# Moving two fill steps of a recurrent mixer's levels behind the level's second set of products

## The chip, the cores and the metric

The kernel runs on one core of a Trainium2 chip. The metric is the time of one execution on the device in microseconds (us), the median of several runs; lower is better. PE is TensorE (the matrix engine; PEld is its weight load), DVE is VectorE, ACT is ScalarE, POOL is GpSimd, SP is SyncE, which issues most transfers.

## The reference

One layer of a hybrid decoder on 16 meta tokens and 512 tokens of 1024 channels, all in float32: an input projection, three mixers side by side (RWKV-7 time mixing, stick-breaking attention, forgetting attention), gates, an output projection, and a mixture of experts. The part that matters here is the RWKV-7 mixer, a recurrence per head over time, with states of 64x64:

```python
def step(S, inp):
    r_t, w_t, k_t, v_t, kk_t, a_t = inp
    sa = jnp.einsum('bhvk,bhk->bhv', S, -kk_t)
    S = (S * w_t[:, :, None, :]
         + sa[..., None] * (kk_t * a_t)[:, :, None, :]
         + v_t[..., None] * k_t[:, :, None, :])
    return S, jnp.einsum('bhvk,bhk->bhv', S, r_t)
...
y = hybrid_mixer(n, ...)      # n @ w_in, three mixers, gates, w_out
h = h + y
h = h + hierarchical_moe(rms_norm(h, norm2_g), ...)
```

## The kernel before

**Chunks and levels.** The recurrence is cut into 8 chunks of 64 tokens (`NCH`, `CH`). Within a chunk it needs the inverse of a triangular 64x64 matrix. The six heads are worked in three pairs (`p` = 0, 1, 2, `RC` = 3). Each pair builds its inverses by doubling, in five levels (`lv` = 1 to 5): the inverse of blocks of twice the size comes from that of the blocks before.

**What a level does.** PE makes a first set of products (L1666: the product H into PSUM bank 5, and beside it one that is needed later, into bank 7; 32 + 32 matmuls, in the trace 64 records for each because a float32 matmul leaves two) and signals `H_psum`. ACT copies H to SBUF (L821) and signals `H_ready`; at levels 2 and 4 it also copies bank 7 (L823), and then it takes out the groups of the input projection that are complete (`groups_out`, L728 to L741). PE waits for `H_ready` (L1673) and makes the second set (L1674 to L1677, signal `G_psum`). DVE merges its results into the two inverses by masked copies (L1118, L1119), the second of which signals `T_ready`, for which the first set of the next level waits (L1665). At levels 1, 3 and 5 DVE also takes bank 7 out (L1115), before it waits for `G_psum`. In the code all small products go through one helper, so the trace has them under L1629.

**Fill.** PE would stand still while ACT and DVE work, so the input projection's attention columns (28 groups and a tail, 8 steps each, `qkv_products`; a step is one matmul of 128 rows by 264, 320 or 325 columns, two records of L1538 or L1543; the tail's step is four small ones side by side, L1535) are cut in steps that are put between: `fill_qkv(n)` issues the next n steps of one generator. The counts are fixed by hand: `TURN_FILL` = 5 ahead of a pair's first level, 2 between a level's two sets, `LEVEL_FILL` = 3 behind the second set, `W_FILL` and `AFFINE_FILL` at a pair's end. In six levels (`NORM_AT`: pair 1 levels 3 to 5, pair 2 levels 1 to 3) two head sums of the attention's norm (`norm_sums`, L1645, 4 records of 264 columns) stand between the two sets in place of the 2 steps. `level_fill(p, lv)` (L324) is the level's total, 3 or 5; ACT reckons with it which groups are complete at each place. The steps end with pair 2 level 4, so that the two steps asked for at pair 2 level 5 are none, and the gate products (`fill`, L1561) follow there.

**What sets the order.** Each engine runs its own instructions in the order in which they are written; between engines only semaphores hold. PE takes weight loads and matmuls in that order, so a wait of PE holds back all fill behind it.

Of the kernel before, what the change touches and what calls it, by code (L numbers as in the profile page):

```python
# [62 lines left out]
LEVEL_FILL = 3  # L63
# [42 lines left out]
def hybrid_layer(nc, x, meta, g1, w_in, mu, w_up, w0, a_up, a0, k_k, k_a, r_k, ln_g, ln_b, f_b, q_g, k_g,  # L106
# [4 lines left out]
    with ExitStack() as ctx:  # L111
# [5 lines left out]
        def sem(name):  # L117
            if name not in sems:
                sems[name] = ctx.enter_context(nc.semaphore(name))
            return sems[name]  # L120
# [185 lines left out]
        for i, (_, cols) in enumerate(pieces):  # L306
            landed.append((landed[i - RING] if RING <= i < N_HOME else 0) + 16 * len(cols))
# [16 lines left out]
        level_fill = lambda p, lv: (0 if (p, lv) in NORM_AT else 2) + LEVEL_FILL  # L324

        pe_order = [(("meta", k_), n_) for k_, n_ in META_FILL]
        for p_ in range(RC):
# [3 lines left out]
            pe_order += [(("w", p_), W_FILL), (("affine", p_), AFFINE_FILL)]  # L331
        last_fill = [k_ for k_, _ in pe_order].index(("H", RC - 1, 5))
        HEAD_FILL = STEPS - sum(n_ for _, n_ in pe_order[:last_fill])
        issued, filled = {}, HEAD_FILL
        for key, n_ in pe_order:
# [37 lines left out]
        def _(sp):  # L373
# [123 lines left out]
            for _, i, second in sorted(ins_ + outs_):  # L497
                if second:
                    sp.wait_ge(sem("down_psum"), PLAN[i][2])
                    expert_out(i)  # L500
                else:
                    sp.wait_ge(sem("gu_psum"), PLAN[i][2])
                    expert_in(i)
# [929 lines left out]
        def _(pe):  # L1433
# [115 lines left out]
            def fill_qkv(count):  # L1549
                for _ in range(count):  # L1550
                    next(qkv_steps, None)
# [15 lines left out]
            def fill(count):  # L1567
                for _ in range(count):
                    next(gate_steps, None)
# [61 lines left out]
            def side_by_side(*products):  # L1631

                for c in range(NCH):
                    for one in products:
                        for q in range(2):
                            ins = product(one[0], q, c, *one[1:])
                return ins
            idq = lambda r, c: ident2[r, :]

            def norm_sums(m):  # L1640
                pe.wait_ge(sem("fsq_ready"), m + 1)
                if m >= 1:
                    pe.wait_ge(sem("fms_ready"), m)
                for hf in range(2):
                    ins = mm(ps[:, hf, 0:HALF], head_ones[:], tmp_shift[:, 0, hf * HALF:(hf + 1) * HALF], start=True, stop=True)  # L1645
                ins.then_inc(sem("norm_psum"), 1)
            for p in range(RC):
                cm = lambda z: (lambda r, c: z[r, p, META + c * CH:META + (c + 1) * CH])
                um = lambda z: (lambda r, c: z[r, c, :])
                vsrc = lambda r, c: U[r, 6 + p, 1 + META + c * CH:1 + META + (c + 1) * CH]  # L1650
                Tm, NTm, W1, W2, RKT, RBT = Ts[p], NTs[p], W1s[p], W2s[p], RKTs[p], RBTs[p]
                BtT, KtT, VT = (body(z, p) for z in (Bt, Kt, At))
                if p == 0:
                    pe.wait_ge(sem("T_ready"), 4)
                side_by_side((7, cm(At), cm(Bt), 0, 0), (0, cm(Bt), cm(At), 0, 1)).then_inc(sem("n_psum"), 1)
                if p >= 1:
                    pe.wait_ge(sem("affine_ready"), 3 * p)
                    pe.wait_ge(sem("y0_ready"), p)
                side_by_side((4, cm(Bt), cm(At), 0, 0), (6, cm(At), idq, 0, 1)).then_inc(sem("nt_psum"), 1)
                fill_qkv(TURN_FILL)  # L1660
                extra = ((cm(Kt), cm(At)), (vsrc, lambda r, c: centre2[r, :]), (cm(Kt), cm(Rt)), (cm(Kt), idq), (cm(Bt), cm(Rt)))
                for lv in range(1, 6):
                    if lv >= 2:
                        pe.wait_ge(sem("x_out"), 3 + 6 * p + lv - 1)
                    pe.wait_ge(sem("T_ready"), 4 + 6 * p + lv)  # L1665
                    side_by_side((5, um(NTm), um(Tm), 0, 1), (7, *extra[lv - 1], 0, 0)).then_inc(sem("H_psum"), 1)  # L1666
                    if (p, lv) in NORM_AT:
                        norm_sums(NORM_AT.index((p, lv)))
                    else:
                        fill_qkv(2)  # L1670
                    if lv == 1:
                        pe.wait_ge(sem("at_ready"), p + 1)
                    pe.wait_ge(sem("H_ready"), 3 + 5 * p + lv)  # L1673
                    if lv < 5:  # L1674
                        side_by_side((6, um(TTm), um(Hm), 1, 0), (4, um(Hm), um(TTm), 1, 1)).then_inc(sem("G_psum"), 1)
                    else:
                        side_by_side((6, um(AKT), um(VT), 0, 1), (4, um(Hm), um(TTm), 1, 1)).then_inc(sem("G_psum"), 1)  # L1677
                    if (p, lv) == (RC - 1, 5):
                        pe.wait_ge(sem("fill_out"), NF)
                        fill(LEVEL_FILL)  # L1680
                    fill_qkv(LEVEL_FILL)
                pe.wait_ge(sem("T_ready"), 4 + 6 * p + 6)
                pe.wait_ge(sem("x_out"), 3 + 6 * p + 5)
                side_by_side((5, um(TTm), um(AtT), 1, 0), (7, cm(Bt), idq, 0, 0)).then_inc(sem("w1_psum"), 1)
                pe.wait_ge(sem("akv_ready"), p + 2)
                if p >= 1:
                    pe.wait_ge(sem("fms_ready"), 3 * p)
                side_by_side((0, um(TTm), um(Hm), 1, 0), (1, um(KtT), um(VT), 0, 0, "first")).then_inc(sem("w2_psum"), 1)
                more = fill if p == RC - 1 else fill_qkv
                more(W_FILL)  # L1690
                pe.wait_ge(sem("w1_ready"), p + 1)
                pe.wait_ge(sem("w2_ready"), p + 2)
                pe.wait_ge(sem("x_out"), 3 + 6 * p + 6)
                side_by_side((4, um(W1), um(BtT), 0, 0), (6, um(VT), um(RKT), 0, 1, "first"))
                side_by_side((5, um(W1), um(RBT), 0, 0), (6, um(W2), um(RBT), 0, 1, "then")).then_inc(sem("q_psum"), 1)
                side_by_side((1, um(BtT), um(W2), 0, 0, "then")).then_inc(sem("d_psum"), 1)
                more(AFFINE_FILL)
# [316 lines left out]
```

## Time and profile before

| | us |
|---|---|
| median of 3 runs | 813.61 |
| lowest and highest | 813.19, 816.47 |
| the profiled execution: whole time | 812.5 |
| the profiled execution: span of its instructions | 810.7 |

All rows are of the profiled execution, and times in them are us from its span's start. The three pairs' levels lie from 173.6 to 280.0. In the timeline a row is a run of like instructions; x64 is a set of products, x4 and x6 are two and three steps of fill. A matmul's end is modelled, so intervals are best taken from start to start.

### The profile page before, as it was taken

To read this page: it belongs to the slowest core of one execution; us is meant where nothing else is said; L and a number is where in the kernel's file an instruction comes from. 1 tells how busy PE (TensorE), PEld (TensorE's weight loads), DVE (VectorE), ACT (ScalarE), POOL (GpSimd) and SP (SyncE) were. 2 spreads that over 40 slices of the span, in tenths; PEclk is the share of its full clock that TensorE was granted. 3 is DMA by queue.
4 is the path that set the end of the run, shared out by engine and by line. 5 is a ranking of instruction groups with operands and counts; after the bars stand their busy time and mean duration, and the time that the engine had idled before them with its cause. 6 is when DMAs were issued, how large, how long until landed. Compare 5 with 4: busy or idle time off the path is not lost.

```text
span 810.7 us, 16955 instructions
## 1 busy us (share of the span) xinstructions
PE 789.3 (97%) x7312; PEld 464.6 (57%) x7312; DVE 289.6 (36%) x547; ACT 205.9 (25%) x408; POOL 101.0 (12%) x213
## 2 busy tenths in 40 slices
PE   9999999999999899899999999999999999999994
PEld 8888888877777554455555555544444563333331
DVE  5333940033333334554544243245311443122112
ACT  4224301122253312433342122540033301011000
POOL 8850000000020100222100000000000011221211
PEclk9999999999999999999999999999999999999998
DMA  7511316200000010528112130455561389999972
GB/s 206 126 52 53 104 53 185 76 3 3 3 5 3 3 29 27 129 54 223 52 53 53 53 78 1 173 155 165 229 263 52 113 298 401 403 384 386 387 272 85
DMA packets 76154, 109.29 MB, mean 135 GB/s; under 512 B 17035, under 2 KB 61211, under 8 KB 71984
## 3 DMA queue, kind: packets, MB, share of 16 engines
q1 hardware_dynamic: 71456, 93.22, 33.7%
q0 software_dynamic: 4624, 14.99, 6.3%
q8 instruction: 58, 0.95, 0.5%
q14 instruction: 16, 0.13, 0.0%
HBM read 99.79 MB, written 10.50 MB: 136 GB/s over the span
## 4 chain that ended last, share of the span: by engine, by line
PE 92%; DMA 4%; DVE 2%; issue 1%; ACT 0%; POOL 0%; SPq 0%; POOLq 0%; DVEq 0%; ACTq 0%
PE ps L1561 21%; PE ps L1455 9%; PE ps L1538 9%; PE ps L1916 9%; PE ps L1849 7%; PE ps L1629 7%; PE ps L1798 6%; PE ps L1543 5%; PE ps L1942 4%; DMA arena<-in_moe_w_up 4%; PE ps L1734 2%; PE ps L1781 2%; PE ps L1439 1%; PE ps L1765 1%; PE ps L1805 1%; PE ps L1885 1%
## 5 line engine op out<-in xcount | busy, mean ns | idle before, releaser
L1561 PE MATMUL ps<-arena 128*128 128x512 f32 x304 | 141.1, 605 | 0.0
L1561 PEld LDWEIGHTS ps<-arena 128*128 128x128 f32 x304 | 54.3, 189 | 58.9 <-issue 58.0
L1916 PE MATMUL ps<-arena 128*32 128x512 f32 x624 | 84.7, 591 | 1.7 <-DMA arena<-in_moe_w_up 1.2
L1455 PE MATMUL ps<-arena 128*128 128x264 f32 x320 | 72.7, 386 | 0.0
L1455 PEld LDWEIGHTS ps<-arena 128*128 128x128 f32 x320 | 60.0, 189 | 11.5 <-ACT arena L762 0.7
L1629 PEld LDWEIGHTS ps<-arena 64*64 64x64 f32 x2784 | 51.6, 134 | 20.3 <-issue 15.0
L1538 PE MATMUL ps<-arena,h 128*128 128x264 f32 x256 | 61.3, 391 | 0.0
L1629 PE MATMUL ps<-arena 64*64 64x64 f32 x2784 | 56.9, 220 | 4.1 <-DVE arena L1119 2.1
L1849 PE MATMUL ps<-arena 128*128 128x512 f32 x128 | 56.0, 594 | 0.0
L1916 PEld LDWEIGHTS ps<-arena 128*32 128x32 f32 x624 | 24.3, 108 | 49.2 <-issue 49.2
L1538 PEld LDWEIGHTS ps<-arena,h 128*128 128x128 f32 x256 | 47.3, 189 | 8.5
L1798 PE MATMUL ps<-yT_all,arena 128*128 128x512 f32 x112 | 50.1, 599 | 0.0
L1942 PE MATMUL ps<-arena 128*32 128x512 f32 x384 | 43.7, 595 | 1.3 <-issue 0.6
L1344 DVE TENSOR_TENSOR arena<-ps,chan 128x512 f32<-128x512 f32 x24 | 15.6, 687 | 74.9 <-PE ps L1903 74.3
L1543 PE MATMUL ps<-arena 128*128 128x320 f32 (+1 forms) x128 | 40.4, 451 | 0.0
L1849 PEld LDWEIGHTS ps<-arena 128*128 128x128 f32 x128 | 23.8, 189 | 28.9 <-issue 28.9
L1211 DVE COPY arena<-ps 128x128 f32<-128x128 f32 (+3 forms) x20 | 9.8, 492 | 82.0 <-PE ps L1769 82.0
L621 POOL DMA_INDIRECT arena<-n_rows,idx x11 | 10.8, 982 | 225.1 <-DVE idx L1328 222.0
L1561 PE MATMUL ps<-arena,yT_all 128*128 128x512 f32 x80 | 38.0, 608 | 0.4 <-ACT arena L741 0.4
L1798 PEld LDWEIGHTS ps<-yT_all,arena 128*128 128x128 f32 x112 | 20.7, 190 | 25.7 <-issue 24.0
L1916 PE MATMUL ps<-yT_all,arena 128*32 128x512 f32 x144 | 35.2, 593 | 0.0
L945 ACT ACTIVATE arena<-ps 128x256 f32<-128x256 f32 x12 | 4.6, 384 | 99.1 <-PE ps L1929 99.1
(339 smaller groups left out, 975.7 us busy)
## 6 DMA issues: line engine op xcount, KB each, us to landing
arena<-in_moe_w_down SPq DMA_DIRECT2D x32, 512.0 KB, 15.3
arena<-in_moe_w_gate SPq DMA_DIRECT2D x13, 1024.0 KB, 12.2
arena<-in_moe_w_up SPq DMA_DIRECT2D x13, 1024.0 KB, 16.0
arena<-in_w_in SPq DMA_DIRECT2D x19, 512.0 KB, 3.9
arena<-in_w_in SPq DMA_DIRECT2D x5, 1024.0 KB, 5.9
h<-in_x SPq DMA_DIRECT2D x8, 512.0 KB, 5.9
arena<-in_w_out SPq DMA_DIRECT2D x1, 4096.0 KB, 13.1
h<-in_w_in SPq DMA_DIRECT2D x3, 1024.0 KB, 5.4
```

The source lines that it names most:

```text
L1344: v.tensor_tensor(xgT[:, s, 4 * k:4 * k + 4, :], ps[:, k, :].rearrange("p (c n) -> p c n", c=4), g2p[:, 4 * k:4 * k + 4].rearrange("p (c a ...
L1455: ins = mm(ps[:, 2 * (n % 2) + hf, 0:HALF], w[:, c, j * P:(j + 1) * P], nT[:, c, hf * HALF:(hf + 1) * HALF], start=(c == 0), stop=(c == DC ...
L1538: ins = mm(ps[:, b, 0:HALF], w[:, c, (j % 2) * P:(j % 2 + 1) * P], nT[:, c, k * HALF:(k + 1) * HALF], start=(c == 0), stop=(c == DC - 1))
L1543: ins = mm(ps[0:r, b, 0:nw], nT[:, c, k0:k0 + r], w[:, c, 0:nw], start=(c == 0), stop=(c == DC - 1))
L1561: ins = mm(ps[:, gate_bank(n), :], weights_of_gate(n)[:, c, :], nT[:, c, META:L], start=(c == 0), stop=(c == DC - 1))
L1629: return mm(ps[half(q ^ f_out), bank, c * CH:(c + 1) * CH], lhs(r, c), rhs(r, c), start=start, stop=part != "first", skip_group_check=part ...
L1734: ins = mm(psf[:, o + k0:o + k1], QK[q64, cq, qs], QK[q64, ck, k0:k1], start=True, stop=True)
L1781: ins = mm(o, V[:, k, v0:v0 + HD], pT[:, u % 2, j, k, :], start=(k == 0), stop=False, skip_group_check=True)
L1798: ins = mm(ps[:, bank(b), :], wpr[dc % 2][:, 3 * b + c, :], yT[b][:, c, :], start=(c == 0), stop=(b == 0 and c == 2), skip_group_check=(b ...
L1849: ins = mm(ps[:, out_bank(t, k), :], merged[:, c, t * P:(t + 1) * P], wout[:, c, k * 512:(k + 1) * 512], start=(c == 0), stop=(c == DC - 1))
L1916: ins = mm(ps[rs, bank, :].rearrange("p (h n) -> p h n", h=2), xgT[:, s, c, rs], w1[ws][:, :, c, :], start=(c == 0), stop=(c == DC - 1))
L1942: ins = mm(ps[rs, 4 + k, :], hT[:, s, c, rs], w2[ws][c][:, 512 * k:512 * k + 512], start=(c == 0), stop=(c == 1))
```

## The change

In a level that has no norm sums the 2 steps between the two sets go, and `level_fill(p, lv)` steps, which are 5 there, stand behind the second set. In the six levels with norm sums it stays 3. The number of steps and their order among themselves stay, and nothing changes on ACT, DVE, POOL or SP.

```diff
                     side_by_side((5, um(NTm), um(Tm), 0, 1), (7, *extra[lv - 1], 0, 0)).then_inc(sem("H_psum"), 1)
                     if (p, lv) in NORM_AT:
                         norm_sums(NORM_AT.index((p, lv)))
-                    else:
-                        fill_qkv(2)
                     if lv == 1:
                         pe.wait_ge(sem("at_ready"), p + 1)
                     pe.wait_ge(sem("H_ready"), 3 + 5 * p + lv)
...
                     if (p, lv) == (RC - 1, 5):
                         pe.wait_ge(sem("fill_out"), NF)
                         fill(LEVEL_FILL)
-                    fill_qkv(LEVEL_FILL)
+                    fill_qkv(level_fill(p, lv))
```

PE's order in pair 0 level 3 (here x32 is 32 matmuls, and x2, x3 and x5 are steps of fill; `waits` names the semaphores of a row's first instruction). Before:

```order
L1629 MATMUL ps<-arena 64x64 [waits T_ready,x_out]
L1629 MATMUL ps<-arena 64x64 x31
L1543 MATMUL ps<-arena 128x320 [waits fill_out,late0]
L1543 MATMUL ps<-arena 128x320
L1629 MATMUL ps<-arena 64x64 [waits H_ready]
L1629 MATMUL ps<-arena 64x64 x31
L1543 MATMUL ps<-arena 128x320 x3
```

and after:

```order
L1629 MATMUL ps<-arena 64x64 [waits T_ready,x_out]
L1629 MATMUL ps<-arena 64x64 x31
L1629 MATMUL ps<-arena 64x64 [waits H_ready]
L1629 MATMUL ps<-arena 64x64 x31
L1543 MATMUL ps<-arena 128x320 [waits fill_out,late0]
L1543 MATMUL ps<-arena 128x320 x4
```

The wait for `H_ready` now comes right behind the first set, and all five steps stand in one stretch behind the second.

PE's order in pair 2 level 4, the last with steps of the projection; here the steps are the tail's, and what moves is the second set of products, to ahead of the tail's steps:

```order
+L1629 MATMUL ps<-arena 64x64 x32
 L1535 MATMUL ps<-arena 16x160 x3
 L1535 MATMUL ps<-arena 16x165
 L1535 MATMUL ps<-arena 16x160 x3
 L1535 MATMUL ps<-arena 16x165
-L1629 MATMUL ps<-arena 64x64 x32
```

## Rows read from the trace of the kernel before

**Rows 1.** The page: PE's busy time; its granted clock in 40 slices

```profile
PE 789.3 (97%) x7312; PEld 464.6 (57%) x7312; DVE 289.6 (36%) x547; ACT 205.9 (25%) x408; POOL 101.0 (12%) x213
...
PEclk9999999999999999999999999999999999999998
```

**Rows 2.** Waits of PE, 150 to 300: in total, times, longest

```profile
PE ps L1629 <- DVE arena L1119: 2.1, 4, 0.8
PE ps L1629 <- issue: 1.4, 3, 0.6
PE ps L1629 <- ACT arena L821: 0.8, 1, 0.8
```

**Rows 3.** Timeline of PE, pair 0 level 1: start, length, what [idle before]

```profile
171.18 2.50 PE L1538 MATMUL ps<-arena,h 128*128 128x264 f32 x10
173.60 1.16 PE L1629 MATMUL ps<-arena 64*64 64x64 f32 x64
174.69 1.16 PE L1538 MATMUL ps<-arena,h 128*128 128x264 f32 x4
175.78 1.16 PE L1629 MATMUL ps<-arena 64*64 64x64 f32 x64
176.87 1.61 PE L1538 MATMUL ps<-arena,h 128*128 128x264 f32 x6
178.72 0.27 PE L1629 MATMUL ps<-arena 64*64 64x64 f32 x2 [0.24 <-DVE arena L1119]
```

**Rows 4.** Timeline of ACT and DVE in the same level

```profile
174.89 0.60 ACT L821 ACTIVATE arena<-ps 128x512 f32<-128x512 f32 x1 [2.92 <-PE ps L1629]
...
177.08 0.73 DVE L1118 COPY_PREDICATED arena<-lev_ts,ps 128x512 f32<-128x512 uint32 x1 [1.49 <-PE ps L1629]
177.85 0.73 DVE L1119 COPY_PREDICATED arena<-lev_st,ps 128x512 f32<-128x512 uint32 x1
```

**Rows 5.** Timeline of PE, pair 0 level 3 and the start of level 4

```profile
183.84 1.16 PE L1629 MATMUL ps<-arena 64*64 64x64 f32 x64 [0.24 <-DVE arena L1119]
184.93 1.34 PE L1543 MATMUL ps<-arena 128*128 128x320 f32 x4
186.21 1.16 PE L1629 MATMUL ps<-arena 64*64 64x64 f32 x64
187.30 1.88 PE L1543 MATMUL ps<-arena 128*128 128x320 f32 x6
189.15 0.27 PE L1629 MATMUL ps<-arena 64*64 64x64 f32 x2
```

**Rows 6.** Timeline of PE, pair 2 levels 4 and 5

```profile
271.64 0.28 PE L1629 MATMUL ps<-arena 64*64 64x64 f32 x2 [0.80 <-DVE arena L1119]
...
273.57 1.16 PE L1629 MATMUL ps<-arena 64*64 64x64 f32 x64
...
276.51 1.16 PE L1629 MATMUL ps<-arena 64*64 64x64 f32 x64 [0.82 <-DVE arena L1119]
278.44 1.16 PE L1629 MATMUL ps<-arena 64*64 64x64 f32 x64 [0.77 <-ACT arena L821]
```

**Rows 7.** Timeline of PE, pair 1: five steps of 320 in one stretch

```profile
211.49 2.96 PE L1543 MATMUL ps<-arena 128*128 128x320 f32 x10
214.38 1.16 PE L1629 MATMUL ps<-arena 64*64 64x64 f32 x64
```

**Rows 8.** The page, costliest groups: busy us, mean ns of one | idle before

```profile
L1538 PEld LDWEIGHTS ps<-arena,h 128*128 128x128 f32 x256 | 47.3, 189 | 8.5
```

**Rows 9.** Waits of PE, 292 to 811, the two longest of seven

```profile
PE ps L1734 <- DVE h L1078: 2.1, 1, 2.1
PE ps L1916 <- DMA arena<-in_moe_w_up: 1.2, 1, 1.2
```

**Rows 10.** Timeline of PE, pair 2 level 2: a set of products and fill

```profile
263.44 0.46 PE L1629 MATMUL ps<-arena 64*64 64x64 f32 x15 [0.58 <-issue]
263.83 1.91 PE L1543 MATMUL ps<-arena 128*128 128x325 f32 x6
```

**Rows 11.** Busy us (count) of PE, PEld, DVE, ACT, POOL; PEclk, DMA share, GB/s

```profile
265.00:280.00 15.00, 11.64 (x456) 8.96 (x454) 5.12 (x8) 5.76 (x14) 1.38 (x2) 1.00 0.02 4
```

## The prediction

> **What bounds the kernel now.** I read the page's busy times first. PE is busy 97% of the span and its granted clock stands at full speed up to the end [rows 1], so the end is set by the sum of what PE does and the little in which it stands still; no other engine comes near. Then the waits of PE in the stretch that the change touches: 2.1 us for DVE's last masked copy, 0.8 us for ACT's copy of H, 1.4 us of "issue" [rows 2]. Then the timeline of single levels, since a change that only moves fill can gain nothing but idle time of PE, and can lose where it uncovers some. The reader should look in each level for two intervals: from the first set's start to the second's, and from there to the next level's first set.
>
> In pair 0 level 1 [rows 3] the first is 175.78 - 173.60 = 2.18 us: a set of products (1.09) and two steps (1.09), with no idle time. ACT has copied H from 174.89 to 175.49 [rows 4], 0.29 us before the second set starts, so here the fill and not ACT sets the second set's start. The second is 178.72 - 175.78 = 2.94 us, and ends with 0.24 us of waiting for DVE: its two copies run from 177.08 to 178.58 [rows 4]. A level is 5.12 us long. Level 2 is alike. From level 3 on the steps are 320 columns wide [rows 5]: 2.37 us to the second set and 2.94 to the next level, 5.31 in all, and no wait before the next level, as three steps of that width (187.30 to 189.15) reach just past DVE's copies. Levels 4 and 5 of pair 0 and levels 1 and 2 of pair 1 repeat this to within 0.03 us (325 columns in the last).
>
> **What the first interval becomes.** Without fill between the sets, PE goes from the first set straight to the wait for H. The trace has this case: in pair 2 level 5 no steps are left, the first set starts at 276.51 and the second at 278.44, after 0.77 us idle for ACT's L821 [rows 6]. That is 1.93 us. Level 4 of that pair gives the same figure, 273.57 - 271.64 = 1.93, although there two of the short tail steps stand between: they end before ACT does. So 1.93 us is what the products, ACT's start and copy and its signal take, and PE can't go below it. It is 0.25 us shorter than 2.18 and 0.44 shorter than 2.37. This is the gain in each level: the two steps were longer than ACT's work.
>
> **What the second interval becomes.** Five steps behind the set. Five in one stretch stand in the trace ahead of the pairs' first levels: 264 wide from 171.18 to 173.60, 2.42 us [rows 3], and 320 wide from 211.49 to 214.38, 2.89 us [rows 7]. With the set's 1.09 that makes 3.51 and 3.98 us. DVE's chain needs 2.94 from the second set's start and is done long before, so its wait of 0.24 us goes, and PE's own work is the bound. The interval grows by 3.51 - 2.94 = 0.57 at 264 columns and 3.98 - 2.94 = 1.04 at 320.
>
> **The sum.** At 264 columns a level becomes 1.93 + 3.51 = 5.44 us from 5.12, that is +0.32, in two levels: +0.64. At 320 it becomes 1.93 + 3.98 = 5.91 from 5.31, +0.60, in five levels: +3.0, and with the others' differences of 0.01 to 0.03 us +3.1. In pair 2 level 4 the first interval stays at 1.93, as ACT bounds it already; behind the second set five tail steps replace three, and since PE stood 0.82 us idle before the next set [rows 6] and the two tail steps took less than 273.57 - 271.64 - 1.09 = 0.84, the interval stays at DVE's 2.94: nothing, at most +0.1. Pair 2 level 5 has no steps to move: nothing. So of nine levels seven pay: 0.64 + 3.1 = **3.7 us**.
>
> A second reckoning by idle time gives the same. Each of the seven levels gets 0.77 to 0.84 us of idle behind its first set (+5.4 to +5.9), two lose 0.24 (-0.5). Each also has one stretch of fill less: at 320 columns 4 matmuls take 1.28, 6 take 1.85 and 10 take 2.89, so 4 and 6 apart cost 0.24 more than 10 together, which is about the 189 ns of a weight load of 128 columns [rows 8] that the small products ahead of a stretch don't hide (-1.4 to -1.7). That is +3.3 to +3.9. The Trainium skill's page "TensorE: Matmul & The Clock Gate", section "Step-by-step: what each phase is for", says that weight loads are pulled ahead of matmuls in flight where the rows don't conflict or the spare weight buffer is free. If that hid the first load of each stretch, merging two stretches would save nothing and the sum would be 1.4 us or more higher; the rows above show a first load that is not hidden, so I keep 3.7.
>
> What comes behind follows: from 292 to the end PE waits in seven places only, the two longest 2.1 and 1.2 us [rows 9], each for an engine or a transfer that PE's own progress released. ACT's instructions are unchanged and its copies of the projection's groups still come behind H, and PE now has more work ahead of the next level, so neither ACT nor DVE gets later than it is needed. The 3.7 us should reach the end whole.
>
> The profiled execution took 812.5 us, which would become 816.2 (span 810.7 to 814.4). The runs' median is 813.61, 1.1 above it, and the forecast for the median is **817.3 us**, +0.46%. About 0.5% (4.1 us) is what a measurement of this kernel can tell from no change, so the forecast lies just inside "the same"; a little more puts it outside.
>
> **Rivals.**
>
> *Slower by more: the instruction stream of PE falls behind.* PE has three short stops for "issue" in the sets of small products, together 1.4 us [rows 2]. The one in pair 2 level 2 is 0.58 us in the middle of a second set [rows 10], and the next stands likewise in level 3. In these sets PE runs through its instructions fastest. Before, wide matmuls stood between two sets; now two sets follow each other with only the wait for H, so the same instructions are used up in 1.93 + 1.09 = 3.02 us instead of 3.27 to 3.46. Both stops are in levels that have norm sums between the sets, where the same stretch takes 3.3 us, and none is in the two levels that already stand at 3.02 [rows 6]. This bounds a new stop at 0.6 to 0.85 us each; one gives 818.1, two give 819.0, and one decides the verdict. The stops could also leave where the order changes, which would take one such amount off.
>
> *Faster: DVE's chain sets the level, and fill is free.* If five steps fitted beside DVE's copies, each level would take 1.93 + 2.94 = 4.87 us, as pair 2 level 4 does, and the seven levels would lose 2 x 0.25 + 5 x 0.44 = 2.7 us: 810.9. It decides at five steps under 2.94 - 1.09 = 1.85 us. Only the tail's steps are that short; 2.42 and 2.89 speak against it.
>
> *Part of it is taken back later.* If the experts' weights or another transfer bounded a late stretch by itself, a delay of 3.7 us ahead of it would shrink. The 1.2 us for a transfer [rows 9] is the only sign, and the transfer is issued when PE has released its buffer. Half taken back gives 815.5.
>
> *The clock.* More short stops could make the chip grant PE less. Between 265 and 280 PE was busy for 11.64 us of 15, with four waits, and the granted clock was 1.00 [rows 11], full speed (2.4 GHz); the new levels, with 0.8 idle in 5.9, stop less. If one level ran at the lower step (1.2 GHz), PE's 5.1 us of work in it would take as much again: 822. The page named above, section "A second HAM failure mode: psum-queue depth-cycling", says that small idle gaps between groups of matmuls, as PSUM banks are cycled, can make the clock swing between its levels. By that rule this kernel should pay in each of the seven levels, far beyond 830; the clock over those 15 us speaks against it.
>
> **How the numbers follow.** The forecast, +3.7 within half a us: 0.62. One or two new stops: 0.18. Part taken back: 0.09. DVE's chain sets the level: 0.04. The clock falls: 0.04. Anything else: 0.03. The sum's own bounds are 3.3 (second reckoning) and 4.2 (0.1 for level 4 of pair 2, and the wider steps); with the runs' spread of some tenths this is 816.5 to 818.1, and with up to two stops above and a part taken back below the range is 815.2 to 819.3. Slower by over 0.5%, above 817.7, are the stops, the clock and about a quarter of the forecast's own case: 0.37. Faster by over 0.5% needs less than 809.5, which none of the cases gives: 0.03. The same: 0.60.
>
> **What would show it.** In the profile after, seven levels should have 0.77 to 0.84 us of waiting for ACT L821 before their second set; PE's waits for L821 from 150 to 300 should be nine (pair 2 levels 4 and 5 among them) with about 7 us in total, and those for DVE L1119 should fall from four to two (0.8 ahead of pair 2 level 4, and less than that ahead of level 5). From set to set, levels should be 5.44 and 5.91 us apart, with 1.93 between the two sets, and pair 2 level 4 still 4.87. The stretch from 173.6 to pair 2 level 5's end should grow by 3.7, and everything behind be shifted by that. I am wrong if the first interval is not 1.93 (then ACT's start or the first product after a wait costs something that the two levels don't show), if five steps behind a second set take other than 2.42 and 2.89, if "issue" rows appear in pairs 0 and 1, or if the shift at 292 is not the shift at the end.

## The result, and the profile after

| | before | after |
|---|---|---|
| median, us (13 runs each, taken together) | 813.14 | 818.48 |
| lowest and highest | 811.22, 816.47 | 815.43, 821.36 |
| profiled execution: span | 810.7 | 817.5 |

The ratio is 1.0054, with a 95% interval of 1.0041 to 1.0068: 3.3 to 5.5 us slower, 4.4 in the middle. That is just past the 0.5% bound of the prediction, with the bound inside the interval. Two executions in the later series, one of before of 1166 us and one of another kernel of 2837 us, are left out of all ratios.

The page after has the same work and the same PE busy time to 0.3 us [rows 1], in a span that is 6.8 us longer. So on balance it is idle time of PE; inside the busy time, work that got faster and work that got slower can still cancel:

```profile
PE 789.6 (97%) x7312; PEld 465.3 (57%) x7312; DVE 289.6 (35%) x547; ACT 206.0 (25%) x408; POOL 101.3 (12%) x213
```

PE's waits in the levels (150 to 310 us) answer to [rows 2]:

```profile
PE ps L1629 <- ACT arena L821: 7.1, 9, 0.9
PE ps L1629 <- issue: 1.4, 2, 0.9
PE ps L1629 <- DVE arena L1119: 1.1, 2, 0.8
```

The wait for ACT's copy of H has gone from one of 0.8 us to nine of 7.1 in total, as announced, and that for DVE from four to two. "Issue", which is idle time of PE for which the profile shows no wait, is 1.4 us in both, but not at the same places, as is shown below.

The timeline of PE in pair 0 level 1 and at the start of level 2, which answers to [rows 3]. Here and below a row is start, length, what, and in brackets the idle time before:

```profile
173.25 1.16 PE L1629 MATMUL ps<-arena 64*64 64x64 f32 x64
175.28 1.16 PE L1629 MATMUL ps<-arena 64*64 64x64 f32 x64 [0.87 <-ACT arena L821]
176.37 2.50 PE L1538 MATMUL ps<-arena,h 128*128 128x264 f32 x10
178.79 0.27 PE L1629 MATMUL ps<-arena 64*64 64x64 f32 x2
```

and in pair 0 level 3 and the start of level 4, for [rows 5]:

```profile
184.25 1.16 PE L1629 MATMUL ps<-arena 64*64 64x64 f32 x64
186.19 1.16 PE L1629 MATMUL ps<-arena 64*64 64x64 f32 x64 [0.78 <-ACT arena L821]
187.28 2.96 PE L1543 MATMUL ps<-arena 128*128 128x320 f32 x10
190.17 0.27 PE L1629 MATMUL ps<-arena 64*64 64x64 f32 x2
```

In level 1 ACT's copy starts at 174.53, 0.75 us before the second set; in level 3 it starts 0.65 us before it.

```profile
174.53 0.60 ACT L821 ACTIVATE arena<-ps 128x512 f32<-128x512 f32 x1 [2.92 <-PE ps L1629]
```

Level 3 has 186.19 - 184.25 = 1.94 us from set to set, then 190.17 - 186.19 = 3.98, and is 5.92 us long. Level 1 is 2.03 and 3.51, 5.54. In pair 0 the five levels run from 173.25 to 202.01, 28.76 us; before, from 173.60 to 199.73, 26.13. Levels 1 and 2 of pair 1 take 11.98 us (217.27 to 229.25) instead of 10.63 (214.38 to 225.01). That is **+2.63 and +1.35, 4.0 us in seven levels**.

Pair 2, levels 4 and 5, for [rows 6]:

```profile
275.39 0.27 PE L1629 MATMUL ps<-arena 64*64 64x64 f32 x2 [0.80 <-DVE arena L1119]
...
277.32 1.16 PE L1629 MATMUL ps<-arena 64*64 64x64 f32 x64 [0.77 <-ACT arena L821]
278.41 1.59 PE L1535 MATMUL ps<-arena 128*16 128x160 f32 x40
280.28 1.43 PE L1629 MATMUL ps<-arena 64*64 64x64 f32 x64 [0.27 <-DVE arena L1119]
282.46 1.16 PE L1629 MATMUL ps<-arena 64*64 64x64 f32 x64 [0.75 <-ACT arena L821]
```

Level 4 is 4.89 us long, from 4.87: the five tail steps fit beside DVE's copies and use up two thirds of PE's idle time there (0.82 us before, 0.27 now). Level 5, which the change leaves alone, has 282.46 - 280.28 = 2.18 us from set to set where it had 1.93: its first set takes 1.43 us instead of 1.16. In the second profile of the same kernel it is 1.93 again, so this comes and goes.

The prediction also asked for the whole stretch. From the first level's first set to the gate products behind pair 2 level 5 it was 106.4 us (173.60 to 279.96) and is 110.7 (173.25 to 283.97): **4.4 us more, not 3.7**. Of this 4.0 is the seven levels. Another 0.6 is a stop for "issue" in the small products between pair 0's last level and pair 1's first, which was 0.29 us and is 0.89:

```profile
214.12 0.33 PE L1629 MATMUL ps<-ident,arena 64*64 64x64 f32 x3 [0.89 <-issue]
```

The stops in pair 2 come to 0.2 less than before, with level 5's counted in.

The two spans differ by 6.8 us. The levels began 0.35 us earlier, so the gate products start 4.0 us later, and the rest lies behind them. The chain of waits of the kernel after, at PE's wait for the scores' inputs (start, length, what):

```profile
334.74 0.70 DVE h L1078
...
335.49 0.87 PE ps L1732 x4
336.35 5.14 PE ps L1561 x8
```

The same eight records took 3.63 us before. The windows say why: busy us of PE, PEld, DVE, ACT, POOL, then PE's granted clock, DMA share and GB/s. Of the kernel after:

```profile
334.00:336.00 2.00, 0.52 (x4) 0.30 (x4) 1.85 (x4) 0.00 (x0) 0.00 (x0) 0.99 1.16 317
336.00:338.00 2.00, 2.00 (x4) 0.84 (x3) 1.49 (x4) 0.31 (x1) 0.00 (x0) 0.50 1.18 291
338.00:340.00 2.00, 2.00 (x4) 0.86 (x3) 0.00 (x0) 1.91 (x4) 1.63 (x2) 0.66 1.18 290
```

In both kernels PE does five small matmuls with the identity here and then waits 2.1 us. Right behind it PE now ran at 0.50 of its clock (1.2 of 2.4 GHz), which cost 5.14 - 3.63 = 1.5 us and 0.14 more in the products ahead. Beyond that PE waited 2.5 us instead of 1.2 [rows 9] for the experts' weights:

```profile
PE ps L1914 <- DMA arena<-in_moe_w_up: 2.5, 1, 2.5
```

With the 4.0 us at the gate products that makes 6.9; small stops make up the small remainder. Whether the change brings these two extras is the first question for the experiments.

### The profile page after: what moved, and what is told of

The parts are those of the page before. It is cut to its first block, busy times and chain, and to the rows that moved or that the text cites. A ratio compares the mean times of both kernels' runs of the same rounds, so it can differ in the third digit from the quotient of the medians.

```text
span 817.5 us, 16955 instructions
## 1 busy us (share of the span) xinstructions
PE 789.6 (97%) x7312; PEld 465.3 (57%) x7312; DVE 289.6 (35%) x547; ACT 206.0 (25%) x408; POOL 101.3 (12%) x213
## 4 chain that ended last, share of the span: by engine, by line
PE 92%; DMA 4%; DVE 2%; ACT 1%; issue 1%; POOL 0%; SPq 0%; POOLq 0%; ACTq 0%; DVEq 0%
PE ps L1561 21%; PE ps L1538 9%; PE ps L1455 9%; PE ps L1914 8%; PE ps L1847 7%; PE ps L1629 7%; PE ps L1796 6%; PE ps L1543 5%; PE ps L1940 4%; DMA arena<-in_moe_w_up 4%; PE ps L1732 2%; PE ps L1779 2%; PE ps L1763 1%; PE ps L1439 1%; PE ps L1803 1%; PE ps L1883 1%
```

## The experiments

My theory: the loss is PE's idle time behind the first set, whose length ACT's copy of H sets (1.93 us from set to set), less what a merged stretch of fill saves; nothing else in the kernel changes. Rivals: a long stretch of fill behind the second set costs by itself; PE's instruction stream is what stalls; the change lowers the clock.

**The changed kernel again**, unchanged.

> The changed kernel again, to see how its runs spread. Its first profile had the levels 4.0 us longer, and besides that 3.4 us at a granted clock of 0.50 right behind a 2.1 us wait of PE at 333 to 335 us (1.7 us lost), and 1.3 us more of waiting for a transfer in the experts' stage. If these two come and go by chance (theory), the fastest runs are about 4 us above the fastest of before and the slower ones 5 to 8 above, and another profile may lack the low clock. If the change causes them (rival), every run is 6 to 7 us above before and the profile has the low clock at the same place.

Measured: 818.91 us (6 runs, 818.39 to 820.48), ratio 1.0068 (1.0046 to 1.0089). The second profile has a span of 817.1, the same low clock, and 2.1 us of waiting for the weights. By itself this spoke for the rival. The 0.89 us stop is 0.59 us here, and the stretch from the first level to the gate products is 110.4 us.

**The kernel before again**, unchanged.

> The kernel before once more, for a second profile. The first had no low clock between 292 and 350 us and 1.2 us of waiting for the experts' weights, the changed kernel's two profiles had one stretch of low clock there and 2.1 and 2.5 us. If both are chance, this profile may show either, and the levels are again 5.12 and 5.31 us long; if the change brings them, it shows a clock of 1.00 there and about 1.2 us.

Measured: 814.21 us, span 812.5. The levels are as before. The two stops for "issue" in pair 2 are gone, and the stretch from the first level to the gate products is 104.7 us instead of 106.4, so that it too differs between executions by 1.7 us. Behind the levels stands this (the span's stretch from 292 to 350):

```profile
292.00:350.00 58.00, 55.87 (x335) 26.03 (x334) 30.41 (x62) 14.26 (x26) 4.10 (x4) 0.97 0.24 64
```

The granted clock is 0.97 there, as after the change (0.97), against 1.00 in the first profile of before. PE's waits of this profile:

```profile
PE ps L1734 <- DVE h L1078: 2.1, 1, 2.1
PE ps L1916 <- DMA arena<-in_moe_w_up: 2.0, 1, 2.0
```

2.0 us for the weights, where the first had 1.2. Both extras come without the change too. Whether the change makes them more frequent or larger is another matter. The wait for the weights is 1.9 to 2.5 us in the five profiles of the changed order (the two above and the three with a filler or a moved wait, below) and 1.2 and 2.0 in the two of before; that it grows with the change is not excluded. A mean clock of 0.994 or less over the whole span was seen in 17 of 42 runs of before and in 11 of 19 of the changed kernel; this sample can't say whether the shares differ, and the mean is a loose sign (the first profile after has the low stretch and a mean of 0.996).

**Small matmuls in the 2.1 us wait.**

```diff
                 if u == 1:
+                    for _ in range(14):
+                        mm(ps[:, 6, 0:P], ident[:], ident[:], start=True, stop=True)
                     pe.wait_ge(sem("gate_out"), EARLY_GATES)
```

> The changed kernel with 14 small matmuls of the identity, whose results nothing reads, in front of the score products that wait 2.1 us for DVE at 333 us. They take about 1.6 us and fit into the wait. If that wait is what the granted clock falls after, the profile has 1.00 from 292 to 350 us, no run shows a clock of 0.993 or less, and the runs spread less: median near 816.5 and 1 to 2 us under the changed kernel's. If the low clock has another cause, the median is that of the changed kernel, or 0.1 above it.

Measured: 818.62 us, ratio 1.0064 (1.0041 to 1.0087). The clock did what was expected, 1.00 from 292 to 350 and 0.996 or more in all 7 runs. The median did not. The timeline of PE shows that I had sized the filler wrong:

```profile
331.62 3.39 PE L1721 MATMUL ps<-ident 128*128 128x128 f32 x28
334.94 0.73 PE L1734 MATMUL ps<-arena 64*128 64x272 f32 x4
```

A float32 matmul leaves two records and I had counted one: 28 records in 3.32 us, 1.2 more than the wait. The filler took back most of the 1.7 us that the clock can give. So once more, with 8 in place of 14, which took 2.05 us (x16):

> The changed kernel with 8 small matmuls in the 2.1 us wait instead of 14. The 14 took 3.32 us (28 records of 0.118 us) and so ran 1.2 us past the wait, which is what the removed low clock (1.7 us) gave. 8 take 1.9 us and fit. Theory (the low clock falls after this wait): no stretch at 0.50 between 292 and 350 us in the profile, median 1 to 1.5 us under the changed kernel's, and 3.5 to 4 us above before. Rival (the low clock comes anyway): median as the changed kernel's.

Measured: 817.35 us, ratio 1.0045 (1.0026 to 1.0063), clock 0.996 or more in all 7 runs, and 1.00 here:

```profile
292.00:350.00 58.00, 57.85 (x494) 28.99 (x493) 29.41 (x62) 14.58 (x26) 4.08 (x4) 1.00 0.24 64
```

By the ratio that is 3.7 us above before, where the changed kernel was 4.4 above. The two intervals overlap, so the gain is not settled. That the low clock of this place follows the wait is well supported: both fillers' profiles lack it, and so does a third with the wait filled (below), while six of the nine profiles with the wait open have it (all but the first of before and those of two single runs below, `only_taken_away` and `wait_ahead`); the fillers' 14 runs have a mean clock of 0.996 or more throughout. With the low clock out of the way the distance to before agrees with that of the levels.

**One step between the sets, four behind.**

```diff
                     if (p, lv) in NORM_AT:
                         norm_sums(NORM_AT.index((p, lv)))
                     else:
-                        fill_qkv(2)
+                        fill_qkv(1)
...
-                    fill_qkv(LEVEL_FILL)
+                    fill_qkv(level_fill(p, lv) - (0 if (p, lv) in NORM_AT else 1))
```

> One step between the two sets and four behind, in the same levels. Theory (the loss is PE's idle time of 0.78 us behind the first set, where ACT's copy sets 1.93 us from set to set): one step takes 0.65 to 0.74 us and fits beside the copy, so the first interval stays 1.93; four steps behind give 1.09 + 1.98 = 3.07 us at 264 columns and 1.09 + 2.35 = 3.44 at 320. Levels 5.00 and 5.37 us long against 5.12 and 5.31 of before: about +0.1 us in all. Rival (a longer stretch behind the second set costs by itself, a step's share each): half of the changed kernel's loss, +2 us.

Measured: 814.35 us, ratio 1.0001 (0.9986 to 1.0015). The timeline of PE, pair 0 level 3:

```profile
183.88 1.16 PE L1629 MATMUL ps<-arena 64*64 64x64 f32 x64
184.97 0.81 PE L1543 MATMUL ps<-arena 128*128 128x320 f32 x2
185.82 1.16 PE L1629 MATMUL ps<-arena 64*64 64x64 f32 x64
186.91 2.42 PE L1543 MATMUL ps<-arena 128*128 128x320 f32 x8
189.26 0.27 PE L1629 MATMUL ps<-arena 64*64 64x64 f32 x2
```

1.94 us from set to set with a step in it, and 5.38 for the level (5.37 expected). In the two first levels of a pair the first interval is 2.03, as in the changed kernel. The seven levels take 0.4 us more than before, where I had expected 0.1, and the rival's +2 us is out. Of the 4.0 us, one step between the sets brings back 3.6: what is lost is the uncovered copy, not the place of the other steps.

**ACT copies H twice**, on the changed kernel.

```diff
+                    done(a.activation(flat(Hm), ps[:, 5, :], ACT.Copy))
                     done(a.activation(flat(Hm), ps[:, 5, :], ACT.Copy), "H_ready")
```

> The changed kernel with ACT copying H twice, the signal behind the second copy. Theory (ACT's copy sets the first interval): 0.63 us more in each of nine levels, 2.56 from set to set instead of 1.93, and in the six levels with norm sums about 0.34 more, as there 0.29 us of the copy's time lay free: about +7.5 us on the stretch of the levels. Rival (PE or its instruction stream sets the 1.93): less than half of that.

Measured: 826.38 us (one run; before 810.41), span 824.6. ACT's two copies (L822 is the second) and PE's second set in pair 0 level 3:

```profile
187.32 0.60 ACT L821 ACTIVATE arena<-ps 128x512 f32<-128x512 f32 x1 [3.95 <-PE ps L1630]
187.95 0.60 ACT L822 ACTIVATE arena<-ps 128x512 f32<-128x512 f32 x1
```

```profile
186.03 1.16 PE L1630 MATMUL ps<-arena 64*64 64x64 f32 x64
188.60 1.16 PE L1630 MATMUL ps<-arena 64*64 64x64 f32 x64 [1.41 <-ACT arena L822]
```

2.57 us from set to set, 0.63 more, and the stretch from the first level to the gate products is 118.1 us instead of 110.7: +7.4 against +7.5 expected. ACT's copy sets the second set's start.

**Only the fill between taken away**, its steps at the head.

```diff
-        level_fill = lambda p, lv: (0 if (p, lv) in NORM_AT else 2) + LEVEL_FILL
+        level_fill = lambda p, lv: LEVEL_FILL
```

> No fill between the two sets and three steps behind: the 16 steps taken away run in the stretch of fill ahead of the pairs. Theory: with 3 steps behind, DVE's copies set the second interval, so every level of the nine is 1.93 + 2.94 = 4.87 us long (0.25 and 0.44 shorter than before), and the 16 steps cost 16 x 0.45 to 0.54 = 7 to 9 us ahead. In all 4 to 6 us slower than before. Rival (ACT or DVE get slower without fill between): levels longer than 4.95.

Measured: 818.17 us (one run; before 813.95). Pair 0 level 3; level 4 starts at 196.77:

```profile
191.90 1.16 PE L1629 MATMUL ps<-arena 64*64 64x64 f32 x64
193.83 1.16 PE L1629 MATMUL ps<-arena 64*64 64x64 f32 x64 [0.77 <-ACT arena L821]
```

1.93 us from set to set and 2.94 from there to the next level, 4.87 together: ACT's and DVE's own speed, the floor that the prediction's "faster" rival rests on. The two first levels of a pair are 4.95 and 4.96 long. A level gets there only with less fill in it, and the fill costs more where it goes: the first level starts 8.5 us later than before.

**The wait for `at_ready` ahead of the first set**, on the changed kernel. It tests why level 1's second set starts 0.75 us behind the start of ACT's copy and the other levels' 0.65.

```diff
+                    if lv == 1:
+                        pe.wait_ge(sem("at_ready"), p + 1)
                     side_by_side((5, um(NTm), um(Tm), 0, 1), (7, *extra[lv - 1], 0, 0)).then_inc(sem("H_psum"), 1)
...
-                    if lv == 1:
-                        pe.wait_ge(sem("at_ready"), p + 1)
                     pe.wait_ge(sem("H_ready"), 3 + 5 * p + lv)
```

> The changed kernel with the wait for at_ready, which stands at level 1 between the two sets behind the wait for H's place, moved ahead of the first set. In the changed kernel the second set of level 1 starts 0.74 to 0.75 us after ACT's copy of H, at the other levels 0.65. Theory (a second wait in front of the set costs PE about 0.1 us once nothing covers it): 0.65 at level 1 too, and level 1 0.1 us shorter in pairs 0 and 1. Rival (level 1 is slower for another reason, such as DVE's use of bank 7): still 0.74.

Measured, pair 0 level 1 (the whole kernel 817.02 us, one run, beside 810.41 for before, which a single pair does not judge):

```profile
173.29 1.16 PE L1629 MATMUL ps<-arena 64*64 64x64 f32 x64
175.23 1.16 PE L1629 MATMUL ps<-arena 64*64 64x64 f32 x64 [0.78 <-ACT arena L821]
```

1.94 us instead of 2.03, and 1.93 in pair 1 level 1: the second wait had cost 0.09.

**An earlier signal**, on the kernel before. The first set reads only the result of DVE's first copy, and yet it waited for both.

```diff
-                        done(v.copy_predicated(Tm, bc(lev_ts[:, lv, :]), bank(6)))
-                    done(v.copy_predicated(TTm, bc(lev_st[:, lv, :]), bank(4)), "T_ready")
+                        done(v.copy_predicated(Tm, bc(lev_ts[:, lv, :]), bank(6)), "T_ready")
+                        done(v.copy_predicated(TTm, bc(lev_st[:, lv, :]), bank(4)), "TT_ready")
+                    else:
+                        done(v.copy_predicated(TTm, bc(lev_st[:, lv, :]), bank(4)), "T_ready")
...
+                    if lv >= 2:
+                        pe.wait_ge(sem("TT_ready"), 4 * p + lv - 1)
                     pe.wait_ge(sem("H_ready"), 3 + 5 * p + lv)
```

> The kernel before, with one thing changed: the next level's first set waits for DVE's first masked copy alone, whose result is all that it reads; the second set waits for the second copy. In pair 0, levels 2 and 3 start 0.24 us earlier, and in pair 2 the waits of 0.80 and 0.82 us ahead of levels 4 and 5 nearly go: the second interval falls from 2.94 to 2.2 there. In all about 2 us of span less, near 0.25%. Rival (the extra wait of PE costs 0.1 us where it stands still): 0.2 us less of that.

Measured: 811.31 us, ratio 0.9979 (0.9963 to 0.9996): 1.7 us faster than before, the one version here whose interval lies below both. No wait for DVE is left in the levels; pair 0's take 25.42 us instead of 26.13. Pair 0 level 3 and the start of level 4:

```profile
185.95 1.16 PE L1631 MATMUL ps<-arena 64*64 64x64 f32 x64
188.86 0.27 PE L1631 MATMUL ps<-arena 64*64 64x64 f32 x2
```

The second interval is 2.91 us here and 2.62 in levels 1 and 2, where it was 2.94 in all: DVE had held back PE by 0.32 us in those two (0.24 was expected) and by 0.03 even where no wait shows. In pair 2, levels 3 and 4 are 4.37 and 4.20 us long, against 5.13 and 4.88 in the second profile of before, which has no stop in level 3. Level 4's first interval is 2.02 instead of 1.93, the 0.1 us of the rival. So each step up to there is as expected. That the 1.7 us are what is left of them is not shown by the profile, in which the gain is hardly to be seen by the end of pair 2: from the first level's first set to the first product behind level 5's fill are 107.7 us (173.98 to 281.70), against 109.1 and 107.5 in the two profiles of before. What cost it lies in level 5:

```profile
273.27 0.69 PE L1631 MATMUL ps<-arena 64*64 64x64 f32 x31
274.68 0.73 PE L1631 MATMUL ps<-arena 64*64 64x64 f32 x33 [0.72 <-issue]
276.26 1.94 PE L1631 MATMUL ps<-arena 64*64 64x64 f32 x64 [0.84 <-ACT arena L821]
```

A stop of 0.72 us for "issue" in the middle of the first set, then 0.84 us for ACT, then a second set that takes 1.94 us instead of 1.16. The profile (span 812.9) was one of its slower executions, with a low clock at three places. One of them is in pair 2's levels, where the profiles of the kernels with the late signal show 1.00:

```profile
276.00:280.00 4.00, 3.74 (x67) 2.72 (x68) 0.94 (x2) 2.06 (x7) 0.00 (x0) 0.57 0.01 4
```

Last, the same with 8 small matmuls in the 2.1 us wait.

> The kernel before with the early signal and with 8 small matmuls in the 2.1 us wait. About 2 us for the signal, and the low clock behind that wait, which a part of the runs of before show (1.7 us each), goes: median 2.5 to 3.5 us under before, about 810.5.

Measured: 812.18 us, ratio 0.9985 (0.9971 to 1.0000). The clock from 330 to 345 was 1.00, and still the time is no better than that of the early signal alone; the expected further gain did not come. Its profile has the same stop (0.73 us) and the same low clock in pair 2's levels as the one above:

```profile
276.00:280.00 4.00, 4.00 (x65) 2.64 (x60) 0.73 (x1) 1.56 (x5) 0.00 (x0) 0.60 0.01 4
```

So in both profiles with the early signal PE stopped and the chip granted less in a place where it had not before. From level 5's first set to the product behind its fill are 8.4 us in both, against 6.2 in both profiles of before. What makes the stop, and whether the low clock follows from it and the wait behind it, is open; in before two waits of 0.8 us stand as close together there, and the clock stayed at 1.00.

## Why the prediction was right, and where it was not

**The first interval.** 1.93 us was forecast from a level that already had no fill; measured 1.94 in five levels and 2.03 in the two that are a pair's first. Right, and doubling ACT's copy shows that the copy sets it. What I had not seen is level 1's second wait, for `at_ready`: in pair 2 level 5, from which I took the figure, no such wait stands. It costs 0.09 us twice. A first interval needed its waits counted as well as its copy.

**The second interval.** Forecast 3.51 and 3.98 us from stretches of five steps elsewhere; measured 3.51 and 3.98. Right, with the saving of a merged stretch in it. If merging two stretches saved nothing, the sum would be 1.4 us higher. The prediction worked that out from what the Trainium skill says of weight loads that are pulled ahead ("TensorE: Matmul & The Clock Gate", "Step-by-step: what each phase is for"), and here the traces don't bear it out: in the seven levels ten records behind the small products took what the rows of before had given for ten in one stretch. The saving is a little smaller than the prediction's 0.24 us, as the 1.85 us that it read for six records held 0.03 us of DVE: with the early signal six take 1.82. Stretches of 4 and 6 records of 320 columns (early signal), 8 (one step between) and 10 (the changed kernel) took 1.27, 1.82, 2.35 and 2.89 us, that is 0.27 a record and 0.19 once per stretch. That this 0.19 is the first weight load fits its 189 ns [rows 8], but no run tests it.

**The sum.** Forecast 3.7 us in seven levels, nothing in pair 2 levels 4 and 5; measured 4.0 and 0.02, in both profiles of the changed kernel (level 5's 0.25 us stand in one of them only). The term that was too small is the first interval, by 0.09 in two levels and by about 0.01 in the rest. The second reckoning reaches the same by idle time; its ends come to 3.2 and 4.0, not 3.3 and 3.9, as its own terms add up.

**What comes behind.** That the loss reaches the end whole is borne out: with the 2.1 us wait filled the ratio gives 3.7 us, plainly it gives 4.4 and, in the second series, 5.5, all with 4.0 in their intervals. The point estimates leave room for up to 1.5 us more than the levels. The stretch of the levels grew by 4.4 us in the first pair of profiles, and the sign that the prediction named for this, an "issue" row in pairs 0 and 1 that grows, was there (0.89 us for 0.29). And "everything behind shifted by that" did not hold for the two profiles, which differ by 6.8. I had taken one execution's clock and its 1.2 us for the weights as fixed; the second profile of the same kernel had 0.97 and 2.0 us. So the forecast's 817.3 is 1.2 below the measured median of 818.48. Of this 0.3 is the levels'; the medians' own distance (5.3) is larger than the ratio's (4.4), and what part of the rest is chance is open.

**The chances.** I had put the line between "the same" and "slower" at 0.5% and the forecast at 0.46%, with 0.60 on the one side and 0.37 on the other. The result stands at 0.54%, on the side of the 0.37. About a quarter of the forecast's own case lay on that side, and the levels' 4.0 us alone would be 0.49%, so the side on which it fell is in part chance. No stop came in the sets of pairs 0 and 1 where two sets now follow each other, which was the rival's mechanism. The stops did move: 0.6 us more at pair 0's end, and 0.25 us in pair 2 level 5's first set. In total they were 1.4 us in both first profiles, 1.4 in the second of the changed kernel, 0.3 in the second of before and 0.3 with the moved wait. They differ between executions of one kernel by as much as between the kernels, so a share of the change in them is neither shown nor excluded. The clock, which I had looked for inside the levels, stayed at 1.00 from 165 to 290 us in both profiles of the changed kernel and in the three with its nine idle gaps of 0.8 us and something else changed. The Trainium skill's rule on clock swings from small gaps between groups of matmuls ("TensorE: Matmul & The Clock Gate", "A second HAM failure mode: psum-queue depth-cycling") is not what the changed levels show: the trace disagrees with it there, and the low clock came behind one longer wait.

## What to carry to other kernels

Fill between two dependent stages is worth what it covers: look for a place in the same trace where it is missing, and take the interval from there, with every semaphore that the waiting set has. Moving fill to behind the second stage is free only as far as PE waits there: the tail's short steps fitted into a wait of 0.82 us, while in the seven levels PE waited 0.24 us at most. Here one step between was nearly enough to cover ACT's copy (at most 0.23 us was left open), two were more than it needs by 0.25 to 0.44 us, and none leaves 0.8 us idle. Before moving fill, look at what each wait really needs: the kernel that signals behind the first of two copies was 1.7 us faster, where reordering the fill gained nothing.

## What the runs showed of the hardware

- A wait on a second semaphore in front of a set of matmuls costs 0.09 us when PE stands still there (0.75 against 0.65 us from the start of ACT's copy), and nothing that shows while PE is busy (2.18 us from set to set in levels 1 and 2 of before alike).
- A stretch of fill of 128 rows by 320 columns in float32 costs 0.27 us a record and 0.19 us once (4, 6, 8 and 10 records: 1.27, 1.82, 2.35, 2.89 us), so that cutting a stretch in two costs 0.19 us.
- Behind a wait of 2.1 us PE's granted clock fell to 0.50 in six of nine profiles, and in one of the two of the kernel before, at a price of some 1.7 us; in the three profiles with matmuls in that wait it did not fall there. In the levels of the changed order nine gaps of 0.8 us within 110 us did not bring it down in five profiles.
- Two executions of one kernel differed by 0.8 us in a wait for weights and by 1.1 us in stops for "issue". One profile of each kernel is not enough to place a difference of 1 or 2 us.
